# A conformer trunk on one core: the convolution module's input projection in plain float32, with nearly all taps on VectorE

### What is the reference?

```python
def conformer_conv_module(h, w_in, dw, norm_g, norm_b, w_out):
    u = h @ w_in                               # 256x2048 @ 2048x4096
    a, g = jnp.split(u, 2, axis=-1)
    u = a * jax.nn.sigmoid(g)
    u = causal_depthwise_conv(u, dw)           # 31 taps for each of 2048 channels
    u = jax.nn.silu(layer_norm(u, norm_g, norm_b))
    return u @ w_out
```

### What does the change do?

The input projection no longer splits anything. `xT32` (plain float32, in `xT`'s place) is written directly by `affine`, and the weights are used as they land. `in_loads` gives w_in 16 chunk slots: the 12 of the three rings `raw`, `w_hi` and `w_lo`, which lie one behind the other (`in_first`), and four behind `glu` (`in_last`); even groups use the first eight, odd ones the others. The three fp32r matmuls of a product become one float32 matmul. PE goes tile by tile, u = 0 to 15: 32 matmuls for the value tile and its gate tile into two banks (0, 1 or 2, 3), gate first within each k; ACT takes the sigmoid of that tile and DVE multiplies. PE starts tile u when DVE has multiplied tile u - 2. The taps are 31 DVE instructions for each tile, 15 of them on PE for tile 15 alone (`LAST_PE_TAPS`, 15 plain float32 diagonal matmuls, no splits). POOL does nothing in this stretch. w_out's first round is rounded by ACT at tile 14 and its `w_lo` is taken by DVE between the taps of tile 14 and the product of tile 15; the second round's `w_lo`, POOL's before, is DVE's, in the loop over the pairs.

```diff
+        def in_loads(sp):
+            v = w_in[0].rearrange("(k p) (s c) -> p k s c", p=P, s=2)
+            end = TURN["w_out"] * RING
+            for g in range(KD // 2):
+                for j in range(IN_SLOTS):
+                    if g >= 2:
+                        in_slot_free(sp, g - 2, j)
+                    elif g == 0 and j < RING:
+                        sp.wait_ge(lo_ready, end - RING + j + 1)
+                    elif g == 1 and j >= RING:
+                        sp.wait_ge(chunks_done, end)
+                    else:
+                        sp.wait_ge(chunks_done, end - RING + j % RING + 1)
...
-            nc.scalar.activation(act[:], ps[:, 4 * b + 2:4 * b + 4, 0:T], ACT.Sigmoid).then_inc(s.act, 1)
+        def tile_sigmoid(a, u):
+            a.wait_ge(gate_products, u + 1)
+            if u >= 2:
+                a.wait_ge(glu_done, u - 1)
+            nc.scalar.activation(act[:, u % 2], ps[:, 2 * (u % 2) + 1, 0:T], ACT.Sigmoid).then_inc(sigmoids, 1)
+
+        def tile_glu(v, u):
+            v.wait_ge(sigmoids, u + 1)
+            v.wait_ge(glu_products, u + 1)
+            if u >= 2:
+                v.wait_ge(tile_done, u - 1)
+            nc.vector.tensor_tensor(glu[:, u % 2, CW - 1:], ps[:, 2 * (u % 2), 0:T], act[:, u % 2], ALU.mult
                                     ).then_inc(glu_done, 1)
...
+        def tile_taps(v, u, n, between):
+
+            o = conv_out[:, u]
+            v.wait_ge(glu_done, u + 1)
+            for j in range(n):
+                tap, src = conv_taps[:, u, j:j + 1], glu[:, u % 2, j:j + T]
+                if j == 0:
+                    step = nc.vector.tensor_scalar(o, src, tap, None, ALU.mult)
                 else:
+                    v.wait_ge(taps, u * (CW - 1) + j)
+                    step = nc.vector.scalar_tensor_tensor(out=o, in0=src, scalar=tap, in1=o, op0=ALU.mult,
+                                                          op1=ALU.add)
...
+                if n == 1:
+                    pe.wait_ge((s.affine_a, s.affine_v)[c % 2], 2 * (c // 2) + 2)
+                else:
+                    pe.wait_ge(s.lo, c + 1)
...
+                to = xT32[:, k] if n == 1 else turned[:, j % 2, kk]
...
-            first_turn("w_in")
-
-
-            with pool.Fori(0, TURN["w_out"] - TURN["w_in"] + 1) as r:
-                for slot in range(RING):
-                    take_lo(pool, r + TURN["w_in"] + 1, slot)
...
+            for u in range(KD - 1):
+                tile_glu(v, u)
+                if u % 4 == 2 and u > 2:
+                    for tok in range(TT):
+                        c_stat(2 * (u // 4 - 1) + tok)
+                tile_taps(v, u, CW, lambda j: None)
+            for slot in range(RING):
+                in_slot_free(v, KD // 2 - 1, slot)
+                take_lo(v, TURN["w_out"], slot)
+            tile_glu(v, KD - 1)
+            tile_taps(v, KD - 1, CW - LAST_PE_TAPS, lambda j: None)
+            v.wait_ge(taps, (KD - 1) * (CW - 1) + CW - LAST_PE_TAPS)
+            v.wait_ge(pe_taps_done, 1)
+            nc.vector.tensor_tensor(conv_out[:, KD - 1], conv_out[:, KD - 1], ps[:, 4, 0:T], ALU.add
+                                    ).then_inc(tile_done, 1)
...
+                if 2 <= j < 2 + RING:
+                    splits(v, TURN["w_out"] + 1, [j - 2])
-            v.wait_ge(lo_ready, (TURN["w_out"] + 2) * RING)
...
+            pe.wait_ge(in_free, 2)
+            before = turn_pe(pe, 1)
+            for u in range(KD):
+                g, m, bank = u // 2, u % 2, 2 * (u % 2)
+                if u % 4 == 2 and u > 2:
+                    pe.wait_ge(in_free, 4)
+                    for tok in range(TT):
+                        c_turn(2 * (u // 4 - 1) + tok)
+                if u >= 2:
+                    pe.wait_ge(glu_done, u - 1)
+                for j in range(IN_SLOTS):
+                    if u == 0:
+                        before(j)
+                    if m == 0:
+                        pe.wait_ge(in_landed[g % 2 * IN_SLOTS + j], 32 * (g // 2 + 1))
+                    for kk in range(2):
+                        k = 2 * j + kk
+                        for side in (1, 0):
+                            col = side * (CE // 2) + kk * 256 + m * P
+                            mm = nc.tensor.matmul(ps[:, bank + side, 0:T], in_slot(g, j)[:, col:col + P], xT32[:, k],
+                                                  start=(k == 0), stop=(k == KD - 1))
...
+            for i in range(LAST_PE_TAPS):
+                j = CW - LAST_PE_TAPS + i
+                mm = nc.tensor.matmul(ps[:, 4, 0:T], diag[:, i], glu[:, 1, j:j + T], start=(i == 0),
+                                      stop=(i == LAST_PE_TAPS - 1))
```

More of the change, by code:

```diff
@@ L70 @@
 for _name, _elements in (("wk", D * KVD), ("wv", D * KVD), ("wq", D * D), ("wo", D * D), ("up0", D * 2 * F),
-                         ("down0", F * D), ("w_in", D * 2 * D), ("w_out", D * D), ("up1", D * 2 * F),
+                         ("down0", F * D), ("w_out", D * D), ("up1", D * 2 * F),
                          ("down1", F * D)):
@@ L286, in halves, with groups @@
                         mm.then_inc(done, 1)
-        def groups(pe, name, n_groups, before, start, cross=True, middle=None, gate_done=None):
+        def groups(pe, name, n_groups, before, start):
             def group(pair, b, before=None):
@@ L301, in group @@
                         before(j)
-                    if j == RING and middle is not None and not (before is not None and b == 0):
-                        middle(pair * 2 + b, b)
                     pe.wait_ge(lo_ready, turn * RING + (slot + 1))
-                    for m in ((0, 1, 2, 3) if cross else (2, 3, 0, 1)):
+                    for m in range(4):
                         for kk in range(2):
@@ L491, in make_diag @@
-        def make_diag(a, to, tile, j, done):
-            for half, taps in enumerate((conv_taps, taps_lo)):
-                nc.scalar.activation(to[:, half], ident[:], ACT.Copy, scale=taps[:, tile, j]).then_inc(done, 1)
-        def cin_diags(a, g, b, part):
-            if part == 0:
-                a.wait_ge(taps_split, 2)
-                a.wait_ge(pe_taps_done, g + 1)
-            for i in range(part * PE_TAPS // RING, (part + 1) * PE_TAPS // RING):
-                j = DVE_TAPS + i
-                make_diag(a, diag[:, b, i], bass.ds(g * 2 + 1, 1), slice(j, j + 1), diag_ready)
@@ L1018, in after @@
                     root(a, s.small, s.std, [1], TOK_STEPS)
-                    if n < 3:
-                        nc.scalar.preload_act_table(ACT.Sigmoid if n == 1 else ACT.Silu)
+                    if n == 1:
+                        nc.scalar.preload_act_table(ACT.Sigmoid)
+                        for j in range(0, KD // 2, 2):
+                            affine(a, n, j)
+                    elif n < 3:
+                        nc.scalar.preload_act_table(ACT.Silu)
                         splits(a, turn, [RING - 1])
@@ L1060, in _ @@
-            with a.Fori(0, KD // 4 - 1) as pair:
-                for b in range(2):
-                    cin_group(pair * 2 + b, b)
-            for b in range(2):
-                cin_group(KD // 2 - 2 + b, b)
-            a.wait_ge(pe_taps_done, 3 + KD // 2)
-            nc.scalar.activation(conv_out[:, KD - 1], ps[:, 4, 0:T], ACT.Copy).then_inc(last_tile_out, 1)
+            a.wait_ge(chunks_done, TURN["w_out"] * RING)
+            for u in range(KD):
+                tile_sigmoid(a, u)
+                if u < LAST_PE_TAPS:
+                    j = CW - LAST_PE_TAPS + u
+                    nc.scalar.activation(diag[:, u], ident[:], ACT.Copy, scale=conv_taps[:, KD - 1, j:j + 1]
+                                         ).then_inc(diag_ready, 1)
+                if u == KD - 2:
+                    for slot in range(RING):
+                        in_slot_free(a, KD // 2 - 2, RING + slot)
+                        round_hi(a, TURN["w_out"], slot)
@@ L1481, in own @@
-            def own(b):
-                return [(diag[:, b, i], DVE_TAPS + i) for i in range(PE_TAPS)]
-            def cin_middle(g, b):
-                pe.wait_ge(diag_ready, g * (2 * PE_TAPS))
-                pe.wait_ge(glu_lo, g + 1)
-                cin_taps(4 * (1 - b), glu_split, own(1 - b))
-            groups(pe, "w_in", KD // 2, turn_pe(pe, 1), cin_start, False, cin_middle, gate_products)
             def c_turn(i):
-                tok, c, bank = C_TURNED[i]
+                tok, c = C_TURNED[i]
```

255 lines of the change are left out of this document (69 added, 186 removed).

### Where does the old version spend its time?

One profiled execution on the slowest core, in us unless ns is written; L12 is line 12 of the kernel. 1 busy time (PEld: TensorE's weight loads), 2 busy tenths in 40 slices (PEclk: granted clock), 3 DMA queues, 4 the chain that ended last, 5 costly groups with the idle time before them and its releaser, 6 DMA issues.

```text
span 2270.0 us, 37362 instructions
## 1 busy us (share of the span) xinstructions
PE 2109.4 (93%) x11575; PEld 1829.5 (81%) x11575; DVE 1582.9 (70%) x2285; ACT 1020.4 (45%) x1410; POOL 244.6 (11%) x109
## 2 busy tenths in 40 slices
PE   8989989999999999998967576989999999999996
PEld 6877778888888888887967576778888888888885
DVE  5558467777677775546789999866767677775545
ACT  4456344444444443433634342544444444443433
POOL 1000010000000000001645653110000000000002
PEclk9997999999999999998988888999999999999998
DMA  7540446565656665554333322446565656666553
GB/s 240 183 145 1 153 145 192 177 201 177 200 180 193 187 230 197 193 192 157 119 114 102 111 93 93 149 151 192 177 202 178 201 179 193 191 227 236 191 193 116
DMA packets 313142, 383.30 MB, mean 169 GB/s; under 512 B 23087, under 2 KB 236127, under 8 KB 312017
## 3 DMA queue, kind: packets, MB, share of 16 engines
q1 hardware_dynamic: 311552, 373.38, 51.6%
q0 software_dynamic: 1232, 6.95, 0.9%
q10 hardware_dynamic: 288, 2.10, 0.2%
HBM read 380.24 MB, written 2.10 MB: 168 GB/s over the span
## 4 chain that ended last, share of the span: by engine, by line
PE 78%; DVE 12%; issue 7%; ACT 1%; DVEq 1%; DMA 0%; SPq 0%; ACTq 0%
PE ps L327 29%; PE ps L323 14%; PE ps L244 10%; PE ps L245 10%; PE ps L246 10%; DVE conv_out L573 6%; DVE x L640 1%; PE ps L280 1%; PE ps L282 1%; PE ps L281 1%; PE ps L1413 1%; PE ps L1425 1%; DMA x<-in_x_dram 0%; DVE w_lo L214 0%; DVEq L564 0%
## 5 line engine op out<-in xcount | busy, mean ns | idle before, releaser
L214 DVE TENSOR_TENSOR w_lo<-raw,w_hi 128x1024 fp32r<-128x1024 f32 x624 | 761.7, 1224 | 538.6 <-ACT w_hi L209 531.0
L209 ACT ACTIVATE w_hi<-raw 128x1024 fp32r<-128x1024 f32 x704 | 743.5, 1058 | 825.1 <-PE ps L246 372.2
L327 PE MATMUL ps<-xT,w_hi 128*128 128x512 f32 x2816 | 967.6, 394 | 2.4 <-DVE xT L697 2.4
L323 PE MATMUL ps<-xT,w_lo 128*128 128x256 f32 x2816 | 753.5, 278 | 0.0
L327 PEld LDWEIGHTS ps<-xT,w_hi 128*128 128x128 f32 x2816 | 516.6, 188 | 110.5 <-DVE xT L697 3.2
L323 PEld LDWEIGHTS ps<-xT,w_lo 128*128 128x128 f32 x2816 | 529.7, 188 | 15.8
L244 PE MATMUL ps<-w_hi,hT 128*128 128x512 f32 x832 | 325.3, 391 | 5.5 <-DVE hT L1321 4.2
L245 PE MATMUL ps<-w_lo,hT 128*128 128x512 f32 x832 | 324.8, 390 | 0.0
L246 PE MATMUL ps<-w_hi,hT 128*128 128x512 f32 x832 | 324.7, 390 | 0.0
L214 POOL TENSOR_TENSOR w_lo<-raw,w_hi 128x1024 fp32r<-128x1024 f32 x80 | 223.3, 2807 | 793.9 <-ACT w_hi L209 793.9
L573 DVE SCALAR_TENSOR_TENSOR conv_out<-glu,conv_taps,conv_out 128x256 f32 (+1 forms) x380 | 257.6, 734 | 8.1
(11 more groups left out here) (170 smaller groups left out, 1720.1 us busy)
## 6 DMA issues: line engine op xcount, KB each, us to landing
raw<-in_ffn_w_up_dram SPq DMA_DIRECT2D x704, 256.0 KB, 3.1
raw<-in_ffn_w_down_dram SPq DMA_DIRECT2D x352, 256.0 KB, 2.9
raw<-in_conv_w_in_dram SPq DMA_DIRECT2D x128, 256.0 KB, 2.8
raw<-in_attn_wq_dram SPq DMA_DIRECT2D x64, 256.0 KB, 2.9
raw<-in_attn_wo_dram SPq DMA_DIRECT2D x64, 256.0 KB, 2.9
raw<-in_conv_w_out_dram SPq DMA_DIRECT2D x64, 256.0 KB, 2.9
raw<-in_attn_wk_dram SPq DMA_DIRECT2D x16, 256.0 KB, 5.9
raw<-in_attn_wv_dram SPq DMA_DIRECT2D x16, 256.0 KB, 3.3
```

What stands on the lines that cost most here:

```text
L209: nc.scalar.activation(w_hi[:, slot, :], raw[:, slot, :], ACT.Copy).then_inc(hi_ready, 1)
L214: v.tensor_tensor(w_lo[:, slot, :], raw[:, slot, :], w_hi[:, slot, :].bitcast(F32), ALU.subtract).then_inc(lo_ready, 1)
L323: nc.tensor.matmul(ps[:, bank, 0:T], wl, xT[:, k, 0:T], start=False, stop=False, skip_group_check=True)
L327: mm = nc.tensor.matmul(ps[:, bank, :], wh, xT[:, k, :], start=(k == 0), stop=(k == KD - 1), skip_group_check=True)
```

### What were the times without the change?

| what | value |
|---|---|
| median of 3 runs | 2269.79 us (2268.48 to 2270.3) |
| profiled execution, first to last instruction | 2270.0 us |
| PE busy | 2109.4 us, 93% |
| DVE busy | 1582.9 us, 70% |
| ACT busy | 1020.4 us, 45% |
| POOL busy | 244.6 us, 11% |
| HBM read | 380.24 MB, 168 GB/s over the span |
| w_in, taps, norm and start of w_out | about 1060 us to 1444 us of the span |

### What happened to the run time?

The edit saved 2.5% of the run time.

The changed kernel takes **2215.37 us** (median of four runs, 2209.79 to 2219.16); the kernel before took 2269.6 in the runs beside it. The ratio is 0.975, with a 95% interval of 0.9729 to 0.9771. The forecast was 2214 and its range 2200 to 2238.

The account below looks back on a forecast made before the run. DVE's steps, held by POOL, were taken to bound the stretch, not the matmuls. Start -14.4, taps -44.2 and w_out +2.7 sum to -55.9: from 2269.8 to 2214 us, range 2200 to 2238.

Parts of the forecast that it names:

- What bounds the stretch: From about 1080 us DVE's steps, held by POOL's low halves, set the time; splitting w_in twice also costs three matmuls a product.
- The tile: Taps stretch: 16.3 us a tile on DVE, 0.52 a chained step; 263.1 us in all against 307.3, so -44.2 us.
- PE's waits: Projection tiles: PE needs 13.8 us a tile against DVE's 16.3, so it waits 2.5 us a tile for DVE's product.
- The start: Centring to first product: centrings no longer held, DVE waits for one tile; first product at 1087.3 instead of 1101.74, -14.4 us.
- I take 1073: Start of w_in on PE: the time in us when its clock rises from 1.2 to 2.4 GHz; half clock until then costs 1.7.
- Rival A: Projection: float32 weight loads not hidden, 0.40 us a record, 25.6 us a tile, PE sets the pace; 2360 us, chance 0.08.
- Rival B: Projection: PE at half clock for much of each tile, 18 us a tile, +27 us; 2240 us, chance 0.09.
- Rival D: Taps: chained step faster than 0.52 us because the handover overlaps, PE paces, 36 us less; 2178 us, chance 0.04.
- w_out: Output projection: second round's four low halves, moved from POOL to DVE, make PE wait; +2.7 us, between 0 and 4.9.
- rival C: Handover to w_out: ACT's rounding waits for chunk 0 one pair earlier, 2 us for each of four pairs; 2222 us, chance 0.07.
- The walk: w_out: stepping through both engines' order, pairs with a low half 3.5 us each, chunk 8 at 26.1 us, chunk 9 at 29.7.
- The base: Starting time for the sum: profiled span 2270.0 us, 0.2 over the kernel before's median of 2269.79.

Follow-up runs that it names:

- two chains: Changed kernel with the last 16 DVE taps of each tile alternating with the first 15 of the next: 2177.36 us, ratio 0.9585 to the kernel before.

### Why the prediction came out, step by step

**What bounds the stretch: right in one half, wrong in the other.** POOL held DVE. The subtractions put back in by themselves cost about 2.2 us each and undid more than the gain; the kernel before without them got its taps down to 261.3 us with PE's work unchanged. But the kernel before did not pay "for splitting w_in twice": on PE the three matmuls were the cheaper form. Its timeline before the change shows them 0.12 us apart at 2.4 GHz:

```profile
1129.79 0.28 PE L313 MATMUL ps<-xT,w_lo 128*128 128x256 f32 x1
1129.91 0.28 PE L314 MATMUL ps<-xT,w_hi 128*128 128x256 f32 x1
...
1130.15 0.28 PE L313 MATMUL ps<-xT,w_lo 128*128 128x256 f32 x1
```

A product was 1130.15 - 1129.79 = 0.36 us and is 2 x 0.216 = 0.43 now, so PE has about 4.6 us more to do for each group of two tiles (64 products by 0.072). It didn't enter the sum, which went by the new records alone. It is paid for out of PE's idle time.

**The tile: right within 0.1 us.** 16.3 us were forecast and 16.35 measured; a step 0.52, and 0.52 measured; a tile with statistics 17.5, and 17.41 measured. All taps 263.1 forecast, 263.0 measured: -44.2 and -44.3. The pieces behind it: four low halves 4.62 us (4.6 forecast), PE's last 15 taps 8.96 (9.6). That the total fits within 0.1 us is partly luck: the 15 tiles took 0.4 us more than forecast and the end 0.45 less. The last part of the timeline of the changed kernel's DVE and PE:

```profile
1331.46 4.62 DVE L208 TENSOR_TENSOR w_lo<-raw,w_hi 128x1024 fp32r<-128x1024 f32 x4
1336.01 0.41 DVE L510 TENSOR_TENSOR glu<-ps,act 128x256 f32<-128x256 f32 x1
...
1345.64 0.42 DVE L1225 TENSOR_TENSOR conv_out<-conv_out,ps 128x256 f32<-128x256 f32 x1 [1.02 <-PE ps L1431]
```

```profile
1336.57 8.96 PE L1431 MATMUL ps<-glu,diag 128*128 128x256 f32 x30 [24.31 <-DVE glu L510]
```

PE was later than DVE there, as forecast, by 1.02 us. Raising PE's share to 20 taps took 1.6 us off the taps (226.7 to 225.1) in the kernel with two chains, where DVE is the later one. What it does in the changed kernel, where PE is, wasn't tried.

**PE's waits: the size right, the place not.** "PE waits 2.5 us a tile" holds only in the second half. PE was at tile 1 when DVE began, and gained those 2.5 us a tile on DVE until it had used up the room; its first wait ends at 1181.6 us. There are six waits on the product, 11.3 us in all:

```profile
PE ps L1420 <- DVE glu L510: 11.3, 6, 3.3
```

As forecast, the wait that cost most clock (3.33 us, then a tile of 16.81 instead of 14.08, 2.7 more) leaves PE no wait behind it. After another (2.27 us, then 15.77) 1.65 us of wait were left. DVE's products stayed 16.35 us apart in both cases, so the half clock cost nothing.

**The start: term mis-sized by 1.5 us.** -14.4 forecast, -15.9 measured. The transposes start 2.35 us earlier (2.1 forecast): besides the centrings, one small product of DVE ahead of them (L627, 0.44 us before and 0.16 now) had been held. And PE had its clock earlier than "I take 1073". The windows of the changed kernel show it (clock in the third column from the right); to compare with times of the forecast, 2.8 us are added, since down0 ended so much earlier in this execution:

```profile
1062.90:1066.30 3.40, 3.40 (x16) 3.40 (x17) 3.04 (x7) 1.59 (x4) 0.00 (x0) 0.50 1.03 345
1066.30:1068.90 2.60, 2.60 (x10) 2.11 (x9) 0.99 (x2) 0.45 (x1) 0.00 (x0) 0.66 1.09 364
1068.90:1072.40 3.50, 3.50 (x26) 3.22 (x25) 0.99 (x2) 1.26 (x3) 0.00 (x0) 1.00 1.10 350
```

A mean of 0.66 over 2.6 us is 2.4 GHz for the last 0.8 of them, so the clock rose at 1068.1, which is 1070.9 on the forecast's scale: 2.1 us less at half clock are 1.05 us. Together with the transposes' 0.25 that is 1.3 of the 1.5.

**Rival A, loads exposed: refuted.** It had 0.08. The Trainium skill, page "TensorE: Matmul & The Clock Gate", section "The mechanism", says that a weight load overlaps matmuls in flight only where the row group differs, though it also names loads into a background weight buffer, which are pulled ahead. Here loads of 190 ns of full 128x128 tiles, fresh from memory, stand behind records 0.216 us apart, with all rows in use by both; the first rule alone doesn't hold here, and the measurement decides. **Rival B** needed PE at half clock for much of each tile: the granted clock over the stretch was 0.94, above the 0.86 of before. **Rival D**, 2178 for a step without the handover, didn't come, but its sum, with PE as the pace, is what the two chains reached: 36.3 us less in the taps, and 2177.36.

**w_out: the size right, the cause wrong.** The step that failed is the one that put +2.7 us on the four low halves that went from POOL to DVE. 2.6 us were lost, but giving the halves back to POOL left w_out at 93.5, while moving the rounding a pair later brought it to 90.5. What cost the time is the mechanism that stood in rival C, ACT's rounding waiting for chunk 0 one pair earlier, at 2.6 us once instead of up to 8. The walk also had a pair with a low half at 3.5 us, and such pairs follow each other at 3.06. It named the place rightly, chunks 8 and 9. That the size came out at 2.7 against 2.6 is luck.

**The base: wrong by some 2 us, unnoticed in the sum.** "Nothing measurable lies around the span" is false. The changed kernel's runs show 2211.99 us with a span of 2210.3 and 2219.16 with 2217.4, so 1.7 to 1.8 us lie around it. In the runs of the kernel before beside the experiments it is 2.2 to 2.3 (2271.49 with 2269.2, for one). The profiled execution of before, with its 2270.0 of span, would by that stand near 2272.3 (an estimate), 2.7 us over its median. And the changed kernel's profiled execution lay 3.4 us under its own median. So the pair of profiles differ by 59.7 us and the medians by 54.2 (2269.6 - 2215.37): the forecast of -55.9 falls between them. The terms that the forecast had were 1.7 us short in all (-57.6 measured), and the changed kernel's runs scatter over 9 us, so a forecast 1.4 us from the median is luck as well.

I left out 2.8 us that the changed kernel's profile was ahead even before the stretch began, +1.4 behind w_out and -0.9 in the small chain. The first of these is scatter of single executions: down0's end lay between 1057.9 and 1062.4 us in kernels whose code is the same up to there. The last is PE's clock: DVE waits 1.32 us for the broadcast instead of 2.17, whose first four records take 0.71 us, where before they took 1.23 at half clock. The 1.4 weren't pursued.

### What carries over to other kernels?

If an instruction lasts longer on average than the same one elsewhere in the same trace (734 against 484 ns here), look at what another engine does meanwhile before changing the instruction: a subtraction on GpSimd stopped VectorE's taps for nearly its whole length (2.19 of 2.35 us), and taking it out took 46 us off the taps with PE's work unchanged. A chain in which each step needs the last pays for the handover each time (0.12 us of 0.52), and two chains side by side don't. When pieces of work of one engine are moved, ask for each wait among them what stands behind it in that engine's queue; a wait one pair too early cost what had been put down to four instructions.

### What I had not expected of the hardware

The same code scatters, and the granted clock with it: the four runs of the changed kernel were 2209.79, 2211.99, 2218.75 and 2219.16 us at mean granted clocks of 0.976, 0.973, 0.969 and 0.969. The slower ones have the lower clock; whether the clock is the cause isn't settled. And plain float32 with full 128x128 weights is no bargain for PE and no catastrophe either: 0.43 us a product of 256 columns against 0.36 for three fp32r matmuls, with loads that nobody sees. What it saves is the splitting: POOL's and ACT's work on 64 chunks, and the holds that go with it.
